# Both units of a pair take their wide products first, then their narrow ones

## The chip, the cores and the metric

The kernel runs on one core of a Trainium2 chip. The metric is the device time of one execution in microseconds (us). The kernel before takes 2759.12 us, the median of three runs (2756.93 to 2760.2).

## The reference

Two transformer blocks, one after the other, on one sequence of 256 tokens with 2048 features, all in float32. What matters here are the large products with weights; cut down they are:

```
proj = rmsnorm(x) @ w_in            # X, Y, G (gates), q, k, v: 2048 deep
mix  = sigmoid(g_rnn) * (y_rnn @ w_rnn_proj) + sigmoid(g_attn) * (y_att @ w_attn_proj)
x    = x + rmsnorm(mix @ w_out)
x    = x + rmsnorm(square(relu(rmsnorm(x) @ w_mlp_up)) @ w_mlp_down)     # 2048 -> 8192 -> 2048
# second block
proj = rmsnorm(x) @ w_in_2
x    = x + concat(three kinds of attention) @ w_out_2
u    = causal depthwise conv of width 3 over rmsnorm(x) @ w_up_2          # 2048 -> 2 * 5632
x    = x + (silu(g) * a) @ w_down_2                                       # a, g are the halves of u
out  = rmsnorm(x)
```

Between them lie a gated linear recurrence, a sliding window attention, and the three kinds of attention of the second block.

## The kernel before, in words

Activations lie transposed: features on the 128 partitions, the 256 tokens along the free side. A product is cut into **units** of 128 output features. One unit reads a 1 MB block of weights, 128 x 2048 float32, that is 16 blocks of 128 x 128. Each float32 operand is split into a high part, rounded to the fast matmul format (fp32r), and a low part, the rest. For each of the 16 weight blocks TensorE runs two products:

- a **wide** one, 512 columns: the high part of the weight times [high | low] of the activation, into the whole of a PSUM bank;
- a **narrow** one, 256 columns: the low part of the weight times the high activation, added into the second half of that bank.

Two units make a **pair**: slot s = 0 uses PSUM bank 0 and weight slots 0 and 1, slot s = 1 uses bank 1 and weight slots 2 and 3. Each weight slot holds half a unit (8 blocks), as high and low part. There is one set of four such slots, so the weights of the next pair go where those of this pair were.

`whole_unit` (lines 657 to 669) runs one unit: 16 wide products (L663), then 16 narrow ones (L668). Its last narrow product on each half of the weights raises `half_done`. `product` (lines 758 to 790) runs a whole product as a loop over pairs, and `product_three` (732 to 756) the first product of a feed-forward layer, with a loop over pairs (L754) at its end. `product2` runs the down projections; it calls `whole_unit` too.

Who feeds and empties TensorE, each engine strictly in the order in which its program is written:

- SP loads the next 1 MB block into `w_raw` (L402) as soon as both low parts made from that buffer are ready.
- ACT rounds a half unit, `w_raw` to `w_hi` (L1298, in `half_hi`). It waits for `half_done` of the same slot one pair earlier.
- DVE makes the low part of that half, `w_raw` minus `w_hi` to `w_lo` (L1992, in `half_lo`), when `hi_ready` says so.
- ACT and DVE also empty the PSUM bank of each finished unit and work on what they took; `acc_free` tells TensorE that the bank is free. TensorE waits for it before the first wide product of the unit that takes the bank next.

The two kinds of work are interleaved by hand. `next_hi` and `next_lo` belong to the unit after the one that is emptied: behind unit 2i they are called for unit 2i+1, and behind unit 2i+1 for unit 2i+2. For the first feed-forward product the loops on ACT and on DVE are, in short:

```
ACT, for s in 0, 1:  next_hi(pair, s)      # two halves of unit 2i+1+s
                     hidden(2i + s)        # L1639, waits for relu_ready of unit 2i+s
DVE, for s in 0, 1:  next_lo(pair, s)      # two halves of unit 2i+1+s
                     merge_up(2i + s)      # L2003, waits for half_done, then acc_free += 1
                     up_part(2i + s - 1)   # L2519
                     relu_square(2i + s)   # L2527, raises relu_ready
```

In the other products the order is:

- MA (attention projection): DVE `next_lo`, merge (L2003), multiply (L2471, frees the bank), low part of the mix before (L2458), mix (L2475); ACT `next_hi`, sigmoid (L1591), rounded mix (L1593), which waits for the mix. MR is the same without the last step, and its bank is free after L2453.
- O (w_out): DVE `next_lo`, merge (L2003); ACT `next_hi`, square (L1354) and gain (L1357) of the merged unit.
- Y: ACT runs high half 0 of the next unit, L1507, the copy of the finished unit (L1499), high half 1, then the gelu (L1503), which waits for DVE's L2333. DVE runs low half 0, the scan (L2325), L2320, the join that frees the bank (L2329), low half 1, L2333, L2317, L2337.
- FU0 and FU1 (w_up_2): ACT `next_hi`, silu (L1916) or L1920 of the pair before, the copy of the finished unit (L1912); DVE `next_lo`, L2909 or L2913 of the pair before, then per unit the join that frees the bank (L2919), L2921 and the convolution (L2922 to L2924).
- B2: DVE `next_lo`, merge (L2003).

The products and their numbers of units, in order: X 16, Q 18, Y 16, G 32, MR 16, MA 16, O 16, UP0 32, DN0 32, UP1 32, DN1 32, C2 12, B2 8, A2 12, FU0 44, FD0 32, FU1 44, FD1 32, with smaller ones between.

Of the kernel before, what the change touches and what calls it, by code (L numbers as in the profile page):

```python
# [25 lines left out]
P = 128  # L26
S = 256
# [7 lines left out]
HALF = SUB // 2  # L35
# [20 lines left out]
U0, N_UNITS, T0 = {}, 0, {}  # L56
# [65 lines left out]
def split_sizes(n):  # L122
    return (n // 2 + n % 2, n // 2)
# [8 lines left out]
def program(nc, dram):  # L132
    with ExitStack() as ctx:
# [20 lines left out]
        w_hi, w_lo = w2[:, :, 0, :], w2[:, :, 1, :]  # L154
# [99 lines left out]
        PS = ctx.enter_context(nc.psum_tensor("PS", [P, 8, 512], F32))  # L254

        def sem(name):
            return ctx.enter_context(nc.semaphore(name))
# [9 lines left out]
        hi_ready = sem("hi_ready")  # L267
        lo_ready = sem("lo_ready")
        half_done = sem("half_done")
        acc_free = sem("acc_free")  # L270
# [347 lines left out]
        def _(pe):  # L618
# [38 lines left out]
            def whole_unit(u, s, n0, n1, bank, rhs, k0, start, stop):  # L657

                sizes, offs = (n0, n1), (0, n0)
                for hf in range(2):  # L660
                    pe.wait_ge(hi_ready, 2 * u + hf + 1)
                    for k in range(sizes[hf]):
                        pe.matmul(PS[:, bank, :], w_hi[:, 2 * s + hf, k * P:(k + 1) * P],  # L663
                                  rhs[:, k0 + offs[hf] + k].rearrange("p a b -> p (a b)"), start=start and hf + k == 0, stop=False)
                for hf in range(2):
                    pe.wait_ge(lo_ready, 4 + 2 * u + hf + 1)
                    for k in range(sizes[hf]):
                        mm = pe.matmul(PS[:, bank, S:2 * S], w_lo[:, 2 * s + hf, k * P:(k + 1) * P],  # L668
                                       rhs[:, k0 + offs[hf] + k, 0, :], start=False, stop=stop and hf == 1 and k == n1 - 1)
                    mm.then_inc(half_done, 1)  # L670

            def first_pair(name, rhs, ready, norm, n_hi, bank):

                u, pair = U0[name], [(0, 0), (1, 1)]
                pe.wait_ge(acc_free, T0[name] + 2)

                def follow(k):
                    if norm is not None:
                        add_square(norm, k)
                    pe.wait_ge(ready[0], ready[1] + k + 1)  # L680

                def high(s, hf, k):
                    c = HALF * hf + k
                    pe.matmul(PS[:, bank + s, :], w_hi[:, 2 * s + hf, k * P:(k + 1) * P], rhs[:, c].rearrange("p a b -> p (a b)"),
                              start=c == 0, stop=False)

                def low_part(s, hf, k):
                    c = HALF * hf + k
                    return pe.matmul(PS[:, bank + s, S:2 * S], w_lo[:, 2 * s + hf, k * P:(k + 1) * P], rhs[:, c, 0, :],
                                     start=False, stop=c == NC_D - 1)  # L690

                pe.wait_ge(hi_ready, 2 * u + n_hi)
                for k in range(HALF):
                    follow(k)
                    for s in range(2):
                        high(s, 0, k)
                pe.wait_ge(lo_ready, 4 + 2 * u + n_hi)
                for s in range(2):
                    for k in range(HALF):
                        mm = low_part(s, 0, k)  # L700
                mm.then_inc(half_done, 1)
                pe.wait_ge(hi_ready, 2 * u + 4)
                pe.wait_ge(lo_ready, 4 + 2 * u + 4)
                for k in range(HALF):
                    follow(HALF + k)
                    for s in range(2):
                        high(s, 1, k)
                        mm = low_part(s, 1, k)
                mm.then_inc(half_done, 3)
# [22 lines left out]
            def product_three(name, n, rhs, ready, extra, banks, behind):  # L732

                u = U0[name]

                def unit(c, bank, evicted):
                    pe.wait_ge(acc_free, 2 + T0[name] + evicted)
                    half_unit(u + c, c % 2, 0, HALF, bank, rhs, 0, True, False)
                    half_unit(u + c, c % 2, 1, HALF, bank, rhs, HALF, False, True)

                first_three(name, rhs, ready, extra, banks)
                unit(3, banks[3], 0)
                unit(4, 0, 1)
                unit(5, 1, 2)
                done = 6
                for upto, then in behind:
                    for c in range(done, upto):
                        unit(c, c % 2, c - 1)
                    then()
                    done = upto  # L750
                if done == n:
                    return
                with pe.Fori(done // 2, n // 2) as i:
                    for s in range(2):  # L754
                        pe.wait_ge(acc_free, T0[name] + 2 * i + s + 1)
                        whole_unit(u + 2 * i + s, s, HALF, HALF, s, rhs, 0, True, True)

            def product(name, n, rhs, mid=None, peel=False, subs=SUB, ready=None, norm=None, first=0, wide=True, joint=0, behind=None, bank=0):

                n0, n1 = split_sizes(subs)

                def pair(i, fresh=False):
                    for s in range(2):
                        u = U0[name] + 2 * i + s
                        follow = ready if isinstance(i, int) and s == 0 else None
                        pe.wait_ge(acc_free, T0[name] + 2 * i + s + (0 if norm == 5 and follow else 1) - 2 * fresh)  # L770
                        if mid is None and not follow:
                            whole_unit(u, s, n0, n1, s, rhs, 0, True, True)
                            continue
                        half_unit(u, s, 0, n0, s, rhs, 0, True, False, follow, wide)
                        if mid is not None:
                            mid(i, s)
                        half_unit(u, s, 1, n1, s, rhs, n0, False, True, follow, wide)
                        if norm == 5 and follow:
                            sum_features(norm)

                if joint:
                    first_pair(name, rhs, ready, norm, n_hi=joint, bank=bank)
                    if behind:
                        behind()
                    if bank:
                        pair(1, fresh=True)
                elif peel or ready:
                    pair(0)
                with pe.Fori(2 if bank else 1 if peel or ready else first, n // 2) as i:
                    pair(i)  # L790
# [73 lines left out]
            def add_square(norm, c):  # L864

                if c == 0:
                    pe.wait_ge(std_ready, norm)
                    pe.wait_ge(ss_step, 2 + NC_D * norm)
                pe.wait_ge(sq_ready, NC_D * norm + c + 1)
                mm = pe.matmul(PS[:, 7, 0:S], ones[:], tmp[c % 2][:, 0:S], start=c == 0, stop=c == NC_D - 1)  # L870
                mm.then_inc(ss_step if c < NC_D - 1 else sums_ready, 1)
# [8 lines left out]
            with pe.Fori(0, 2) as bh:  # L880
                pe.wait_ge(xr_lo, 8 * bh + 8)
                for hx in range(4):
                    s, hf = hx // 2, hx % 2
                    u = U0["RG"] + 2 * bh + s
                    pe.wait_ge(lo_ready, 4 + 2 * u + hf + 1)
                    pe.wait_ge(rg_evac, 4 * bh + hx + 1)
                    for b in range(2):
                        for m in range(2):
                            acc = PS[:, 2 + 2 * hf + b, m * S:(m + 1) * S]
                            for kk in range(2):  # L890
# [5 lines left out]
                                mm = pe.matmul(acc, w1, r0, start=False, stop=kk == 1)  # L896
# [108 lines left out]
            for j in range(CMP_LEN):  # L1005
                for br in range(2):
                    lo, up = HD * br, HD * br + HD
                    mm = pe.matmul(PS[:, 2 + br, 0:KV_C * N_CMP], cw1[lo:up, j, :],
                                   kpe[lo:up].rearrange("p v n j -> p (v n) j")[:, :, j],
                                   start=j == 0, stop=j == CMP_LEN - 1)  # L1010
# [4 lines left out]
            for kv in range(KV_C):  # L1015
                mm = pe.matmul(PS[0:N_CMP, 7, kv * HD:(kv + 1) * HD], hid[:, 1, kv * N_CMP:(kv + 1) * N_CMP],
                               cw2[:, 1, :], start=True, stop=True)
# [7 lines left out]
            def turn2(bank, e, slot):  # L1025
                for b in range(3):
                    mm = pe.transpose(PS[:, bank, b * P:(b + 1) * P], sb2[:, e, slot, b * P:(b + 1) * P], ident)  # L1027
                return mm
# [140 lines left out]
            for k in range(4):  # L1169
# [10 lines left out]
                for g in range(2):  # L1180
                    mm = turn2(5 + g, e, g)
# [46 lines left out]
            for h in range(NC_D // 2):  # L1228
# [5 lines left out]
                for n, (j, k) in enumerate(steps):  # L1234
# [7 lines left out]
                    mm = pe.matmul(acc, w1, h_hi[:, 6 + k, :], start=False, stop=k == SUB_B - 1)  # L1242
# [1828 lines left out]
```

## Time and profile before

| what | value |
|---|---|
| median of three runs | 2759.12 us |
| the profiled execution's own time | 2759.8 us |
| its span, first to last instruction | 2758.0 us |
| granted TensorE clock, mean | 0.996 |
| TensorE matmul busy | 2718.9 us, 99% |
| weight loads busy | 2393.4 us, 87% |
| DVE busy | 1947.8 us, 71% |
| ACT busy | 1333.1 us, 48% |
| HBM, mean over the span | 185 GB/s |

Busy shares are means over all stages. Matmuls are pipelined, so that the record of one (391 ns for a wide one) is longer than the distance to the next. L663 is line 663 of the kernel. In the windows, a row gives the stretch (us from the span's start) and its length, then for TensorE's matmuls, its weight loads, DVE, ACT and POOL the busy time and the number of instructions, then the granted clock (1.00 is 2.4 GHz), the mean busy share of the DMA engines and GB/s. In a timeline, a row gives the start, the time from the first start to the last end of the instructions merged in it, the engine, the line, the operation, what it writes and reads, and their count; in brackets the idle time of that engine before it and what ended it.

### The profile page before, as it was taken

To read this page: it belongs to the slowest core of one execution; us is meant where nothing else is said; L and a number is where in the kernel's file an instruction comes from. 1 tells how busy PE (TensorE), PEld (TensorE's weight loads), DVE (VectorE), ACT (ScalarE), POOL (GpSimd) and SP (SyncE) were. 2 spreads that over 40 slices of the span, in tenths; PEclk is the share of its full clock that TensorE was granted. 3 is DMA by queue.
4 is the path that set the end of the run, shared out by engine and by line. 5 is a ranking of instruction groups with operands and counts; after the bars stand their busy time and mean duration, and the time that the engine had idled before them with its cause. 6 is when DMAs were issued, how large, how long until landed. Compare 5 with 4: busy or idle time off the path is not lost.

```text
span 2758.0 us, 49219 instructions
## 1 busy us (share of the span) xinstructions
PE 2718.9 (99%) x16376; PEld 2393.4 (87%) x16376; DVE 1947.8 (71%) x3026; ACT 1333.1 (48%) x2132; POOL 110.3 (4%) x206
## 2 busy tenths in 40 slices
PE   8999999999999999999999999999999999999998
PEld 7888988888888888888888898798988888888887
DVE  8788777777757764456655765866798875688855
ACT  6755555544454443334444444644654443444443
POOL 0000000001010000000000000100000000000000
PEclk9999999999999999999999999999999999999999
DMA  6454544445564556665554554444555555555554
GB/s 217 173 181 169 201 152 151 151 171 184 183 209 143 196 194 214 207 206 215 213 198 183 184 184 161 146 172 144 178 179 196 184 176 196 190 189 191 180 171 166
DMA packets 83165, 503.24 MB, mean 182 GB/s; under 512 B 9674, under 2 KB 17914, under 8 KB 31504
## 3 DMA queue, kind: packets, MB, share of 16 engines
q1 hardware_dynamic: 79824, 490.77, 50.7%
q0 software_dynamic: 3120, 11.14, 1.2%
q8 instruction: 48, 0.79, 0.1%
q10 hardware_dynamic: 144, 0.30, 0.0%
q14 instruction: 29, 0.24, 0.0%
HBM read 500.02 MB, written 10.55 MB: 185 GB/s over the span
## 4 chain that ended last, share of the span: by engine, by line
PE 93%; DVE 4%; ACT 1%; issue 1%; DMA 1%; DVEq 0%; ACTq 0%; SPq 0%
PE PS L663 40%; PE PS L668 21%; PE PS L634 13%; PE PS L638 7%; PE PS L836 1%; PE PS L837 1%; PE PS L838 1%; PE PS L651 1%; PE PS L652 1%; PE PS L653 1%; PE PS L727 1%; DVE w L1992 1%; PE PS L1027 1%; ACT w L1298 1%; PE PS L933 0%
## 5 line engine op out<-in xcount | busy, mean ns | idle before, releaser
L1992 DVE TENSOR_TENSOR w<-w_raw,w 128x1024 fp32r<-128x1024 f32 (+2 forms) x916 | 1037.9, 1168 | 348.3 <-ACT w L1298 345.9
L1298 ACT ACTIVATE w<-w_raw 128x1024 fp32r<-128x1024 f32 (+2 forms) x916 | 886.8, 1007 | 349.8 <-PE PS L668 224.5
L663 PE MATMUL PS<-h,w 128*128 128x512 f32 x1648 | 393.7, 391 | 0.0
L663 PE MATMUL PS<-u,w 128*128 128x512 f32 x1492 | 359.5, 391 | 0.0
L663 PEld LDWEIGHTS PS<-h,w 128*128 128x128 f32 x1648 | 303.0, 188 | 59.3 <-issue 0.4
L634 PE MATMUL PS<-h,w 128*128 128x512 f32 x1328 | 342.9, 400 | 0.8 <-ACT w L1298 0.8
L663 PE MATMUL PS<-f,w 128*128 128x512 f32 x1392 | 332.2, 391 | 0.0
L663 PEld LDWEIGHTS PS<-u,w 128*128 128x128 f32 x1492 | 273.0, 188 | 52.0
L663 PEld LDWEIGHTS PS<-f,w 128*128 128x128 f32 x1392 | 255.9, 188 | 49.5
L634 PEld LDWEIGHTS PS<-h,w 128*128 128x128 f32 x1328 | 238.9, 188 | 59.0 <-issue 13.8
L668 PEld LDWEIGHTS PS<-h,w 128*128 128x128 f32 x1648 | 211.3, 191 | 8.0
L668 PE MATMUL PS<-h,w 128*128 128x256 f32 x1648 | 213.8, 283 | 0.0
L668 PEld LDWEIGHTS PS<-u,w 128*128 128x128 f32 x1492 | 193.8, 191 | 8.7
L668 PE MATMUL PS<-u,w 128*128 128x256 f32 x1492 | 196.4, 283 | 0.0
L638 PEld LDWEIGHTS PS<-h,w 128*128 128x128 f32 x1328 | 180.9, 190 | 13.5
L638 PE MATMUL PS<-h,w 128*128 128x256 f32 x1328 | 184.6, 282 | 0.0
L668 PEld LDWEIGHTS PS<-f,w 128*128 128x128 f32 x1392 | 178.5, 191 | 6.8
L668 PE MATMUL PS<-f,w 128*128 128x256 f32 x1392 | 180.6, 283 | 0.0
L1912 ACT ACTIVATE low<-PS 128x256 f32<-128x256 f32 x88 | 33.9, 385 | 202.0 <-PE PS L668 202.0
L1639 ACT ACTIVATE u<-tmp 128x256 f32 (+1 forms) x64 | 26.7, 417 | 193.9 <-DVE tmp L2527 193.9
L2003 DVE TENSOR_REDUCE tmp<-PS 128x256 f32<-128x512 f32 x99 | 68.3, 690 | 46.8 <-PE PS L668 38.5
L663 PE MATMUL PS<-d,w 128*128 128x512 f32 x368 | 88.0, 391 | 0.6 <-ACT w L1298 0.6
(410 smaller groups left out, 3211.6 us busy)
## 6 DMA issues: line engine op xcount, KB each, us to landing
w_raw<-in_w_FU SPq DMA_DIRECT2D x88, 1024.0 KB, 4.8
w_raw<-in_w_UP SPq DMA_DIRECT2D x64, 1024.0 KB, 4.8
w_raw<-in_w_DN SPq DMA_DIRECT2D x64, 1024.0 KB, 4.9
w_raw<-in_w_FD SPq DMA_DIRECT2D x64, 704.0 KB, 4.1
w_raw<-in_w_G SPq DMA_DIRECT2D x32, 1024.0 KB, 4.8
w_raw<-in_w_Q SPq DMA_DIRECT2D x18, 1024.0 KB, 4.8
w_raw<-in_w_X SPq DMA_DIRECT2D x16, 1024.0 KB, 4.9
w_raw<-in_w_Y SPq DMA_DIRECT2D x16, 1024.0 KB, 4.8
```

What stands on the lines that cost most here:

```text
L634: pe.matmul(PS[:, bank, :], w0[:, k * P:(k + 1) * P], rhs[:, k0 + k].rearrange("p a b -> p (a b)"), start=start and k == 0, stop=False)
L638: mm = pe.matmul(PS[:, bank, S:2 * S], w1[:, k * P:(k + 1) * P], rhs[:, k0 + k, 0, :], start=False, stop=stop and k == n - 1)
L651: pe.matmul(acc, w0, r[:, 0, :], start=start and k == order[0], stop=False)
L652: pe.matmul(acc, w0, r[:, 1, :], start=False, stop=False)
L653: mm = pe.matmul(acc, w1, r[:, 0, :], start=False, stop=last)
L663: pe.matmul(PS[:, bank, :], w_hi[:, 2 * s + hf, k * P:(k + 1) * P], rhs[:, k0 + offs[hf] + k].rearrange("p a b -> p (a b)"), start=start a ...
L668: mm = pe.matmul(PS[:, bank, S:2 * S], w_lo[:, 2 * s + hf, k * P:(k + 1) * P], rhs[:, k0 + offs[hf] + k, 0, :], start=False, stop=stop and ...
L727: pe.matmul(PS[:, banks[n], :], w0, rhs[:, c].rearrange("p a b -> p (a b)"), start=c == 0, stop=False)
L1298: act.activation(w_hi[:, 2 * s + hf, 0:n * P], w_raw[:, s, off * P:(off + n) * P], ACT.Copy)\
L1912: act.activation(low[:, s, :], PS[:, s, S:2 * S], ACT.Copy).then_inc(low_ready, 1)
L1992: tt(w_lo[:, slot, 0:n * P], w_raw[:, s, off * P:(off + n) * P], w_hi[:, slot, 0:n * P].bitcast(F32), ALU.subtract).then_inc(lo_ready, 1)
L2003: return dve.tensor_reduce(out, PS[:, s, :].rearrange("p (a b) -> p b a", a=2), AX.X, ALU.add)
```

## The change

A new function `whole_pair` runs both units of a pair together: the 16 wide products of unit 2i into bank 0, the 16 wide ones of unit 2i+1 into bank 1, then the 16 narrow ones of unit 2i and the 16 narrow ones of unit 2i+1. The waits are those of before, each in front of the same products: `acc_free` before a unit's first wide product, `hi_ready` before 8 wide ones, `lo_ready` before 8 narrow ones. `half_done` is raised four times, by the last narrow product of each half. No other engine's program is changed.

It is called in `product`, except for X, for products with other work between their halves (`mid`: Q) and for a first pair that follows its input piece by piece (`ready`), and in the loop of `product_three`. `product2` and the products written out by hand (G, C2, A2 and others) stay as they were. The pairs that change are: Y 8, MR 8, MA 8, O 3, UP0 9, UP1 16, B2 4, FU0 21, FU1 22, in all 99 pairs.

```
+            def whole_pair(name, i, rhs):
+
+                for s in range(2):
+                    pe.wait_ge(acc_free, T0[name] + 2 * i + s + 1)
+                    for hf in range(2):
+                        pe.wait_ge(hi_ready, 2 * (U0[name] + 2 * i + s) + hf + 1)
+                        for k in range(HALF):
+                            pe.matmul(PS[:, s, :], w_hi[:, 2 * s + hf, k * P:(k + 1) * P],
+                                      rhs[:, HALF * hf + k].rearrange("p a b -> p (a b)"), start=hf + k == 0, stop=False)
+                for s in range(2):
+                    for hf in range(2):
+                        pe.wait_ge(lo_ready, 4 + 2 * (U0[name] + 2 * i + s) + hf + 1)
+                        for k in range(HALF):
+                            mm = pe.matmul(PS[:, s, S:2 * S], w_lo[:, 2 * s + hf, k * P:(k + 1) * P],
+                                           rhs[:, HALF * hf + k, 0, :], start=False, stop=hf == 1 and k == HALF - 1)
+                        mm.then_inc(half_done, 1)
...
                 with pe.Fori(done // 2, n // 2) as i:
-                    for s in range(2):
-                        pe.wait_ge(acc_free, T0[name] + 2 * i + s + 1)
-                        whole_unit(u + 2 * i + s, s, HALF, HALF, s, rhs, 0, True, True)
+                    whole_pair(name, i, rhs)
...
                 def pair(i, fresh=False):
+                    if name != "X" and mid is None and not (isinstance(i, int) and ready):
+                        whole_pair(name, i, rhs)
+                        return
                     for s in range(2):
```

## Rows read from the trace of the kernel before

**Rows 1.** The page, busy time, share of the span and instructions of each engine.
```profile
PE 2718.9 (99%) x16376; PEld 2393.4 (87%) x16376; DVE 1947.8 (71%) x3026; ACT 1333.1 (48%) x2132; POOL 110.3 (4%) x206
```

**Rows 2.** Windows, stretch and its length, busy us by engine, clock: UP1, then nine stages.
```profile
1200.55:1378.69 178.14, 178.14 (x1027) 157.45 (x1026) 118.00 (x157) 74.78 (x95) 8.38 (x16) 1.00 0.59 209
sum 1104.29, PE 1104.29 PEld 975.37 DVE 857.04 ACT 519.48 POOL 23.86; mean PE 122.70 PEld 108.37 DVE 95.23 ACT 57.72 POOL 2.65
```

**Rows 3.** Timeline of TensorE in UP1: one unit, then parts of two groups.
```profile
1300.75 3.82 PE L663 MATMUL PS<-h,w 128*128 128x512 f32 x16
1304.41 2.08 PE L668 MATMUL PS<-h,w 128*128 128x256 f32 x16
...
1302.82 1.75 PE L663 MATMUL PS<-h,w 128*128 128x512 f32 x7
...
1304.76 1.60 PE L668 MATMUL PS<-h,w 128*128 128x256 f32 x12
```

**Rows 4.** Timeline of UP1, DVE and ACT after the unit that ended at 1300.92.
```profile
1300.95 0.69 DVE L2003 TENSOR_REDUCE tmp<-PS 128x256 f32<-128x512 f32 x1 [0.32 <-PE PS L668]
...
1302.45 0.42 ACT L1639 ACTIVATE u<-tmp 128x256 f32 x1 [3.25 <-DVE tmp L2527]
1302.87 2.01 ACT L1298 ACTIVATE w<-w_raw 128x1024 fp32r<-128x1024 f32 x2
1303.96 2.36 DVE L1992 TENSOR_TENSOR w<-w_raw,w 128x1024 fp32r<-128x1024 f32 x2 [1.65 <-ACT w L1298]
```

**Rows 5.** Timeline of O's start: TensorE has waited for ACT.
```profile
750.01 2.01 ACT L1298 ACTIVATE w<-w_raw 128x1024 fp32r<-128x1024 f32 x2
...
751.21 0.93 PE L663 MATMUL PS<-d,w 128*128 128x512 f32 x3 [0.56 <-ACT w L1298]
```

**Rows 6.** Timeline of MA: DVE's merge and ACT's rounded mix.
```profile
689.69 0.69 DVE L2003 TENSOR_REDUCE tmp<-PS 128x256 f32<-128x512 f32 x1
...
691.63 0.42 ACT L1593 ACTIVATE d<-tmp 128x256 f32 x1 [3.00 <-DVE tmp L2475]
```

**Rows 7.** Timeline of Y, DVE from a low half over the join to the gelu.
```profile
270.92 1.23 DVE L1992 TENSOR_TENSOR w<-w_raw,w 128x1024 fp32r<-128x1024 f32 x1 [0.52 <-ACT w L1298]
...
272.98 0.42 DVE L2329 TENSOR_TENSOR tmp<-PS,tmp 128x256 f32<-128x256 f32 x1
...
274.45 0.42 DVE L2333 TENSOR_TENSOR tmp<-tmp,rstd_g 128x256 f32<-128x256 f32 x1
...
274.90 0.42 ACT L1503 ACTIVATE tmp<-tmp 128x256 f32<-128x256 f32 x1 [2.49 <-DVE tmp L2333]
```

**Rows 8.** Timeline of O, after the unit that ended at 768.15.
```profile
768.31 0.69 DVE L2003 TENSOR_REDUCE qy<-PS 128x512 f32 x1
...
769.94 2.00 ACT L1298 ACTIVATE w<-w_raw 128x1024 fp32r<-128x1024 f32 x2
```

**Rows 9.** Timeline of FU1, after the unit that ended at 2412.34.
```profile
2412.46 0.39 ACT L1912 ACTIVATE low<-PS 128x256 f32<-128x256 f32 x1 [1.85 <-PE PS L668]
...
2412.91 0.43 DVE L2919 TENSOR_TENSOR tmp<-PS,low 128x256 f32<-128x256 f32 x1
...
2415.67 2.35 DVE L1992 TENSOR_TENSOR w<-w_raw,w 128x1024 fp32r<-128x1024 f32 x2
...
2417.94 0.42 DVE L2913 TENSOR_TENSOR u<-tmp,u 128x256 f32 x1
```

**Rows 10.** Timeline of MR, after the unit that ended at 605.69.
```profile
606.63 0.43 DVE L2453 TENSOR_TENSOR gates<-tmp 128x256 f32 x1
```

**Rows 11.** Timeline of the starts of FD0 and FD1.
```profile
2254.24 1.65 PE L634 MATMUL PS<-u,w 128*128 128x512 f32 x6 [1.13 <-ACT w L1298]
...
2624.71 2.93 PE L634 MATMUL PS<-u,w 128*128 128x512 f32 x6 [2.55 <-ACT w L1298]
```

**Rows 12.** Windows (columns as in rows 2): UP0's first products, and the start of FD1.
```profile
841.00:849.00 8.00, 6.23 (x34) 5.20 (x35) 7.90 (x16) 3.91 (x10) 0.00 (x0) 1.00 0.02 8
...
2624.70:2628.10 3.40, 3.39 (x11) 2.81 (x11) 3.29 (x4) 1.94 (x3) 0.00 (x0) 0.54 0.17 28
```

## The prediction

> **What bounds the kernel now.** I read the busy shares first: TensorE is busy 99% of the span, DVE 71%, ACT 48% [rows 1]. The page's chain of waits says the same, 93% of it being TensorE. Then I read windows over the changed stages: together they last 1104.29 us and TensorE is busy in all of it; in UP1 DVE is busy 118.00 of 178.14 us, ACT 74.78 [rows 2]. So TensorE's own stream sets the time there, and the question is whether the new order keeps it fed. The timeline gives the stream: a unit is 3.65 us of wide products (1300.75 to 1304.41), then 1.91 us of narrow ones, 5.57 us in all, a pair 11.13 us [rows 3].
>
> **Part 1, fewer changes of width.** Inside a group 7 wide products take 1.75 us, 12 narrow ones 1.60. Taking off one record (0.39 and 0.28), the distances are 0.227 and 0.120 us, so 16 and 16 would take 5.545 us where a unit takes 5.57 [rows 3]. The change between widths costs some 0.022 us a unit. A pair now has it once: 99 pairs x 0.022 = 2.2 us gained, if nothing else moves.
>
> **Part 2, the signals come late.** This decides. Call e the moment when unit 2i's result is complete. The last narrow product starts 0.12 before the next group and its record is 0.28, so e is 0.16 after its group's end. Before, unit 2i+1 (5.57 us) still lay between, and the next pair began 5.41 us after e. Now only the 16 narrow products of unit 2i+1 do (1.92 us), and it should begin 1.76 us after e. Call that due time T. The second unit's first wide product is due at T + 3.65 (before: 5.57 after T). `half_done` for the two weight slots of unit 2i comes at e - 0.96 and e.
>
> But ACT and DVE run in written order, and in most stages the work on the finished unit stands ahead of the next rounding. Each such chain is longer than 1.76 us. I work out two waits a pair: A, ahead of the pair, and B, ahead of its second unit. Terms used throughout:
> - A high half takes ACT 1.05 us, and DVE starts 0.04 later (1302.87 to 1303.96) [rows 4]. Two take 2.01, so that the next ACT instruction starts 0.09 before the record of the last ends.
> - Two low halves keep DVE 2.27 us (2415.67 to 2417.94) [rows 9].
> - A starved TensorE: the high half ended at 750.01 + 1.05 = 751.06, the product started at 751.21, and three took 0.93 in place of 0.84. I take 0.24 us [rows 5].
>
> *UP0, UP1 (25 pairs).* ACT must do L1639 of unit 2i before the high half of unit 2i+2. A: merge 0.03 after e (1300.95 against 1300.92), L1639 1.50 later [rows 4], 0.33 for it, 1.05, 0.24: 3.15, less 1.76 = 1.39. B starts with that high half, whose end is 0.24 before the pair begins: -0.24 + 0.04 + 2.27 (low halves ahead of unit 2i+1's merge) + 1.50 + 0.33 + 1.05 + 0.24 = 5.19, less 3.65 = 1.54. The first pair of each stage has no B: 25 x 1.39 + 23 x 1.54 = 70.2 us.
>
> *MA (8).* From the merge to L1593 is 1.94 us [rows 6], and it starts 0.11 after e. A: 0.11 + 1.94 + 0.33 + 1.05 + 0.24 - 1.76 = 1.91. B, as above with 1.94 for 1.50: 1.98. 8 x 1.91 + 7 x 1.98 = 29.1 us. O's first units need the last mix piece by piece: 1 us more, an estimate (bounds 0 and 2).
>
> *Y (8).* Here the bank is late. High half at e - 0.86, 1.05, 0.04; from the low half to the join 2.06 (270.92 to 272.98) [rows 7]; join 0.42, 0.24: 2.95, so A = 1.19. From one join to the next: 1.47 to L2333, 0.45 to the gelu [rows 7], 0.33, 1.05, 0.04, 2.06: 5.40, so B = 1.75. The last pair hands over to V, which uses other banks: 7 x 2.94 = 20.6 us.
>
> *O (3).* From merge to high half 1.63 us, merge 0.16 after e [rows 8]. A = 0.16 + 1.63 + 1.05 + 0.24 - 1.76 = 1.32; B = -0.24 + 0.04 + 2.27 + 1.63 + 1.05 + 0.24 - 3.65 = 1.34. 3A + 2B = 6.6 us.
>
> *FU0, FU1 (43).* Bank 0 is free in time: copy 0.12 after e, join 0.45 later, 0.43, 0.24: 1.24. Bank 1 isn't: after the join of unit 2i come its convolution (2.76 from 2412.91 to 2415.67), two low halves 2.27, L2913 0.34, the join 0.43, 0.24 [rows 9]. From e that is 0.12 + 0.45 + 2.76 + 2.27 + 0.34 + 0.43 + 0.24 = 6.61, against 1.76 + 3.65 = 5.41: B = 1.20. 41 x 1.20 = 49.2 us. The silu chain of the last pair is some 2.7 us later for the same reason, and FD0 and FD1 already wait for it, 1.13 and 2.55 us [rows 11]: 5.4 us more. FD0's gap then passes the 2.55 us after which FD1's products ran at half clock (0.54 over 3.4 us) [rows 12]: 1.7 us more.
>
> *MR (8), B2 (4).* MR frees bank 0 at 606.63 + 0.43, 1.37 us after the unit's end at 605.69 [rows 10]; with 0.24 that is 1.61 of 1.76. For bank 1: 1.28 to the start of the low halves, 2.27, 0.33, 1.24 and 0.24 make 5.36 of 5.41. No wait, but nothing to spare. B2 has only a merge: 0.12 + 0.69 + 0.24 = 1.05. I take 0; the upper bound is 0.3 a pair, 4 us.
>
> The weight transfers stay hidden: in UP1 unit 2i+1's low halves end some 7.5 us into a pair that now lasts 14.1, and its buffer is next read 3.9 us into the pair after, 10 us later.
>
> **Sum.** 70.2 + 29.1 + 1 + 20.6 + 6.6 + 49.2 + 5.4 + 1.7 - 2.2 = 181.6 us. On the profiled execution's 2759.8 us that is 2941.4; the median of the runs is 0.7 lower, so I say 2941 us. Some 120 waits stand in the sum; 0.3 us off on each is 37 us, so its own range is 2895 to 2975. A pair should take 14.1 us in UP and Y, 15.0 in MA, 12.3 in FU, 11.1 in MR and B2.
>
> **Rival 1, the clock falls.** Two waits of 1.2 to 2 us in 14 us could make TensorE's clock drop to 1.2 GHz again and again. For it: after 2.55 us idle the next 3.4 us had 0.54 of full clock. Against: in UP0's first products TensorE is busy 6.23 of 8.00 us, 78%, at full clock [rows 12]; UP would be at 11.1 of 14.1, 79%, MA at 74%. One drop of 3.4 us costs at most 1.7 us of work; behind A it would mostly fill wait B. So count one behind each B: MA and Y only, 14 x 1.7 = 24, giving 2965; all 80 waits B of the sum, 136, giving 3077.
> The Trainium skill ("TensorE: Matmul & The Clock Gate", A second HAM failure mode: psum-queue depth-cycling) tells of a kernel whose short idles between groups of matmuls, one per turn of PSUM banks, made the clock swing between its two levels and cost throughput; by that rule the price of this rival would be due. The trace does not bear it out at 78% busy with gaps about 1 us long, and has no stage with gaps of 1.5 to 2 us.
>
> **Rival 2, the queues give more.** If ACT's instruction behind the wait were not held, the high halves would follow `half_done` alone, and only the bank waits remain: Y 20.6, FU 49.2 and the 7.1 at FD, less 2.2: 75 us, 2834. Against: L1639 held ACT idle for 3.25 us and the high half came 0.42 after it [rows 4].
>
> **Rival 3, the other side: not slower.** Eviction keeps within the narrow group, as in MR and B2, and only part 1 is left: 2759.1 - 2.2 = 2756.9. It decides at 1.52 us from e to the last signal for A and 5.17 for B; the rows give 2.7 to 3.4 and 6.4. It would need the chains of four stages to be half as long.
>
> **How the numbers follow.** The forecast has 0.80, rival 1 0.12, rival 2 0.05, rival 3 0.03. The range 2885 to 2990 takes the forecast's own range and the cheap end of rival 1; the dear end, rival 2 and rival 3 are left out. A measurement of this kernel tells 0.2% (5.5 us) from no change: slower 0.97, the same 0.02, faster 0.01.
>
> **What would show it.** In the timeline of UP1: TensorE idle some 1.4 us before each group of wide products into bank 0, released by ACT's L1298, and 1.5 us before those into bank 1; L1298 directly behind L1639. In Y and FU TensorE is released by DVE's L2329 and L2919. MR and B2 without gaps at 11.1 us a pair. A mean clock of 0.99 or more; below 0.97 it is rival 1. The prediction is wrong if UP1 stays near 178 us (about 223 expected) or FU1 near 245 (270).

## The result, and the profile after

The kernel after takes 2947.06 us, the median of four runs (2944.88 to 2948.79); the kernel before, on the same chip, 2758.02 us (2756.61 to 2760.2). The ratio is 1.068, with a 95% interval from 1.0668 to 1.0693: slower by some 189 us, against 181.6 in the forecast. The profiled execution after has a span of 2946.2 us. Only the line numbers of the kernel moved: L1298 of before is L1316 after, L1992 is L2010, L2003 is L2021, L2329 is L2347, L2919 is L2937, L1639 is L1657. `whole_pair`'s wide products are L679, its narrow ones L685.

The page of after, first the busy shares (the counterpart of [rows 1]), then the chain that ended last:

```profile
PE 2759.7 (94%) x16376; PEld 2393.6 (81%) x16376; DVE 1941.8 (66%) x3026; ACT 1326.4 (45%) x2132; POOL 110.3 (4%) x206
...
PE 72%; DVE 13%; issue 7%; ACT 5%; DVEq 1%; DMA 1%; ACTq 1%; SPq 0%
```

TensorE was 93% of that chain before and is 72% now; DVE and ACT, whose busy times are within 7 us of those before [rows 1], have come onto it. What TensorE waits for, in the view of waits (us in total, times, longest):

```profile
PE PS L679 <- ACT w L1316: 82.2, 66, 1.8
PE PS L679 <- DVE tmp L2937: 35.4, 40, 0.9
PE PS L679 <- DVE tmp L2347: 17.0, 14, 1.6
...
PE PS L634 <- ACT w L1316: 8.7, 5, 4.1
```

The first three lines are 120 waits in front of wide products, 66 for a rounding and 54 for a join that frees a bank. The kernel before has one such wait in front of its wide products, 0.6 us at O's start [rows 5]. Windows over six stages of after, columns as in [rows 2] (UP1, MA, Y, MR, FU0, FU1):

```profile
1289.80:1513.05 223.25, 186.89 (x1027) 157.18 (x1025) 114.40 (x156) 73.79 (x95) 8.38 (x16) 1.00 0.49 167
679.39:799.00 119.61, 96.34 (x512) 80.97 (x512) 66.63 (x98) 37.76 (x58) 0.00 (x0) 0.97 0.40 140
242.88:351.60 108.72, 91.75 (x504) 77.53 (x503) 70.70 (x121) 45.01 (x74) 0.00 (x0) 1.00 0.43 152
587.66:677.00 89.34, 89.34 (x514) 78.63 (x512) 62.23 (x86) 41.93 (x66) 9.26 (x19) 1.00 0.50 177
2149.23:2407.00 257.77, 240.05 (x1350) 205.75 (x1349) 201.35 (x336) 110.93 (x169) 0.00 (x0) 1.00 0.48 169
2534.27:2802.75 268.48, 250.75 (x1411) 214.92 (x1410) 205.66 (x342) 114.32 (x173) 0.00 (x0) 1.00 0.49 169
```

UP1 takes 223.25 us where it took 178.14 [rows 2]. MR is the exception: TensorE is busy in all of its 89.34 us. The timeline of one pair in UP1 (DVE, ACT and TensorE), the counterpart of [rows 3] and [rows 4]:

```profile
1313.07 0.69 DVE L2021 TENSOR_REDUCE tmp<-PS 128x256 f32<-128x512 f32 x1 [3.55 <-PE PS L685]
...
1314.56 0.42 ACT L1657 ACTIVATE u<-tmp 128x256 f32 x1 [6.48 <-DVE tmp L2545]
1314.88 1.99 ACT L1316 ACTIVATE w<-w_raw 128x1024 fp32r<-128x1024 f32 x2
1315.95 2.36 DVE L2010 TENSOR_TENSOR w<-w_raw,w 128x1024 fp32r<-128x1024 f32 x2 [1.52 <-ACT w L1316]
...
1315.97 3.96 PE L679 MATMUL PS<-h,w 128*128 128x512 f32 x16 [1.03 <-ACT w L1316]
1318.23 0.68 DVE L2021 TENSOR_REDUCE tmp<-PS 128x256 f32<-128x512 f32 x1
...
1319.72 0.42 ACT L1657 ACTIVATE u<-tmp 128x256 f32 x1 [2.85 <-DVE tmp L2545]
1320.14 2.01 ACT L1316 ACTIVATE w<-w_raw 128x1024 fp32r<-128x1024 f32 x2
...
1321.25 3.94 PE L679 MATMUL PS<-h,w 128*128 128x512 f32 x16 [1.32 <-ACT w L1316]
```

Follow it downwards: merge at 1313.07, L1657 1.49 us later, the high half 0.32 behind it, and TensorE starts 1.09 after that. Then DVE has the two low halves first (1315.95), so the merge of unit 2i+1 comes only at 1318.23, and the same chain ends at 1321.25. TensorE begins its second unit 5.28 us after its first, where 3.65 would do: 1.63 for wait B with the slow first products behind wait A.

The last matmul starts 188.2 us later than before. By the starts of the same products in both profiles this is made up of: Y +20.7; the hand-over from MR to MA +2.6; MA +31.5; O +7.5 with its start; from O to UP0 +1.7; UP0 +24.7; UP1 +45.1; the small products between C2 and B2 -1.6; B2 +1.2; FU0 +23.2; FD0's start +3.9; FU1 +23.5; FD1's start +3.6; the rest are shifts under 0.4 us.

### The profile page after: what moved, and what is told of

Read it like the earlier page. It is cut to its first block, busy times and chain, and to the rows that moved or that the text cites. A ratio compares the mean times of both kernels' runs of the same rounds, so it can differ in the third digit from the quotient of the medians.

```text
span 2946.2 us, 49219 instructions
## 1 busy us (share of the span) xinstructions
PE 2759.7 (94%) x16376; PEld 2393.6 (81%) x16376; DVE 1941.8 (66%) x3026; ACT 1326.4 (45%) x2132; POOL 110.3 (4%) x206
## 4 chain that ended last, share of the span: by engine, by line
PE 72%; DVE 13%; issue 7%; ACT 5%; DVEq 1%; DMA 1%; ACTq 1%; SPq 0%
PE PS L679 15%; PE PS L663 13%; PE PS L634 12%; PE PS L685 7%; PE PS L668 7%; PE PS L638 6%; ACT w L1316 3%; DVE w L2010 3%; DVE tmp L2021 1%; DVE tmp L2937 1%; PE PS L854 1%; PE PS L855 1%; PE PS L856 1%; PE PS L651 1%; DVE tmp L2941 1%
## 5 line engine op out<-in xcount | busy, mean ns | idle before, releaser
L2010 DVE TENSOR_TENSOR w<-w_raw,w 128x1024 fp32r<-128x1024 f32 (+2 forms) x916 | 1037.9, 1168 | 367.5 <-ACT w L1316 365.0
L1316 ACT ACTIVATE w<-w_raw 128x1024 fp32r<-128x1024 f32 (+2 forms) x916 | 886.0, 1006 | 405.7 <-PE PS L668 139.9
L679 PE MATMUL PS<-h,w 128*128 128x512 f32 x1440 | 354.8, 400 | 97.2 <-ACT w L1316 77.9
L679 PEld LDWEIGHTS PS<-h,w 128*128 128x128 f32 x1440 | 266.4, 189 | 175.3 <-ACT w L1316 99.6
L679 PE MATMUL PS<-f,w 128*128 128x512 f32 x1376 | 332.2, 394 | 35.5 <-DVE tmp L2937 35.4
L634 PE MATMUL PS<-h,w 128*128 128x512 f32 x1328 | 342.8, 400 | 0.8 <-ACT w L1316 0.8
L679 PEld LDWEIGHTS PS<-f,w 128*128 128x128 f32 x1376 | 252.4, 188 | 102.1 <-ACT w L1316 49.4
L634 PEld LDWEIGHTS PS<-h,w 128*128 128x128 f32 x1328 | 238.9, 188 | 59.0 <-issue 14.5
L638 PEld LDWEIGHTS PS<-h,w 128*128 128x128 f32 x1328 | 181.0, 190 | 13.5
L638 PE MATMUL PS<-h,w 128*128 128x256 f32 x1328 | 184.7, 282 | 0.0
L685 PEld LDWEIGHTS PS<-h,w 128*128 128x128 f32 x1440 | 178.7, 192 | 3.5
L685 PE MATMUL PS<-h,w 128*128 128x256 f32 x1440 | 179.6, 283 | 0.0
L685 PEld LDWEIGHTS PS<-f,w 128*128 128x128 f32 x1376 | 170.8, 192 | 3.3
L2021 DVE TENSOR_REDUCE tmp<-PS 128x256 f32<-128x512 f32 x99 | 68.0, 687 | 158.2 <-PE PS L685 149.8
L685 PE MATMUL PS<-f,w 128*128 128x256 f32 x1376 | 171.8, 283 | 0.0
L1657 ACT ACTIVATE u<-tmp 128x256 f32 (+1 forms) x64 | 26.6, 416 | 267.9 <-DVE tmp L2545 267.9
L679 PE MATMUL PS<-d,w 128*128 128x512 f32 x352 | 83.3, 392 | 4.3 <-ACT w L1316 4.3
```

Of the source, the lines that this page charges most:

```text
L634: pe.matmul(PS[:, bank, :], w0[:, k * P:(k + 1) * P], rhs[:, k0 + k].rearrange("p a b -> p (a b)"), start=start and k == 0, stop=False)
L638: mm = pe.matmul(PS[:, bank, S:2 * S], w1[:, k * P:(k + 1) * P], rhs[:, k0 + k, 0, :], start=False, stop=stop and k == n - 1)
L679: pe.matmul(PS[:, s, :], w_hi[:, 2 * s + hf, k * P:(k + 1) * P], rhs[:, HALF * hf + k].rearrange("p a b -> p (a b)"), start=hf + k == 0, s ...
L685: mm = pe.matmul(PS[:, s, S:2 * S], w_lo[:, 2 * s + hf, k * P:(k + 1) * P], rhs[:, HALF * hf + k, 0, :], start=False, stop=hf == 1 and k = ...
L1316: act.activation(w_hi[:, 2 * s + hf, 0:n * P], w_raw[:, s, off * P:(off + n) * P], ACT.Copy)\
L2010: tt(w_lo[:, slot, 0:n * P], w_raw[:, s, off * P:(off + n) * P], w_hi[:, slot, 0:n * P].bitcast(F32), ALU.subtract).then_inc(lo_ready, 1)
```

## The experiments

Ratios are to the kernel before, with their 95% intervals. The edits are shown shortened, and the comments in them are explanations. The first four change the kernel after in one stage. With whole_pair kept, each puts one thing elsewhere in ACT's or DVE's order, so that one of the named waits should go.

**ACT's hidden work one unit later in UP.** L1639 of unit 2i+s-1 in place of 2i+s, behind the high halves.

```
 for s in range(2):
     next_hi(U0[f"UP{hx}"] // 2 + i, s, n)
-    hidden(2 * i + s, s)
+    if not (isinstance(i, int) and i == 0 and s == 0):
+        hidden(2 * i + s - 1, 1 - s)
```

> The kernel after, with one edit on ACT in UP0's changed pairs and UP1: the rounding of a hidden block (L1639 of the kernel before) is done one unit later, so that it no longer stands between the end of a unit and the high halves of the next pair. Theory of the late signals: both waits A (1.39 us) and B (1.54 us) of a pair go, since the high halves then wait for half_done alone; pairs of 11.1 us in UP1 in place of 14.06, 25 x 1.39 + 23 x 1.54 = 70 us less than the kernel after: about 2877 us. Rival (the new order of the matmuls costs TensorE itself, by its banks or weight loads, and the waits only show it): pairs stay near 14 us, 2940 us or more.

Measured: 2878.03 us, ratio 1.0433 (1.0416 to 1.0451). Its waits:

```profile
PE PS L679 <- DVE tmp L2942: 35.4, 40, 0.9
PE PS L679 <- ACT w L1316: 28.0, 20, 1.8
PE PS L679 <- DVE tmp L2352: 16.9, 14, 1.6
```

46 of the 66 waits for ACT are gone, and with them 69 us; the pairs of UP1 all take 11.113 us. The wide and narrow products are in the new order still, so it isn't the order that costs time there but what ACT has ahead of the high half.

**DVE's low halves last in UP.** The low halves of unit 2i+2 stand behind the merge of unit 2i+1.

```
+next_lo(U0[f"UP{hx}"] // 2 + i, 0, n)
 for s in range(2):
-    next_lo(U0[f"UP{hx}"] // 2 + i, s, n)
     unit(2 * i + s, s)
+next_lo(U0[f"UP{hx}"] // 2 + i, 1, n)
```

> The kernel after, with one edit on DVE in UP0's changed pairs and UP1: the low halves of the next pair's first unit are made behind the merge of this pair's second unit, not ahead of it. Theory: A and B are two separate chains. A (1.39 us) doesn't hold these low halves and stays; B loses 2.27 us and goes: pairs of 12.5 us in UP1, 23 x 1.54 = 35 us less than the kernel after: about 2912 us. Rival (one cause for both waits): both go or both stay, 2877 or 2947 us.

Measured: 2910.92 us, ratio 1.0556 (1.0539 to 1.0574). Pairs of UP1 take 12.41 to 12.45 us, the second unit starts 3.76 to 3.80 us after the first. Wait A stands, wait B is gone, and with it 23 of the 66 waits for ACT: the two low halves ahead of the second merge are what made B.

**The join before the low halves in FU.**

```
+conv_join(i, 0)                # L2919, frees bank 0
 conv(i, 0)
-next_lo(U0[name] // 2 + i, 1, n)
 if not first:
     hidden_lo(i - 1)
+conv_join(i, 1)                # L2919, frees bank 1
+next_lo(U0[name] // 2 + i, 1, n)
 conv(i, 1)
```

> The kernel after, with one edit on DVE in FU0 and FU1: the join that frees bank 1 is done ahead of the low halves of the next pair's first unit, not behind them. Theory: 2.27 us leave the chain of 6.61 us, so the wait for the bank (1.20 us) goes. But the low halves are later, so is the load of the next weights, and the high half of the second unit then comes some 0.7 us late in every other pair: pairs of 11.1 and 11.8 us in turn, 41 x 0.84 = 34 us less than the kernel after: about 2912 us. If the wait for the bank went and nothing took its place it would be 2898 us; if the bank wasn't the cause, 2947 us.

Measured: 2916.22 us, ratio 1.0572 (1.0555 to 1.059). Its waits:

```profile
PE PS L679 <- ACT w L1316: 89.1, 84, 1.8
PE PS L679 <- DVE tmp L2347: 17.0, 14, 1.6
```

The line for the join, 35.4 us, is gone, and ACT's has 18 waits more. ACT's timeline in FU1 says where they come from:

```profile
2579.46 2.01 ACT L1316 ACTIVATE w<-w_raw 128x1024 fp32r<-128x1024 f32 x2 [2.03 <-DMA w_raw<-in_w_FU]
...
2590.43 2.01 ACT L1316 ACTIVATE w<-w_raw 128x1024 fp32r<-128x1024 f32 x2 [1.03 <-DMA w_raw<-in_w_FU]
```

The low halves are later now, so `w_raw` is free later, and in every other pair the rounding of the second unit waits for its 1 MB too long: pairs of some 11.2 and 11.8 us in turn. The bank of the second unit was the wait in FU: its 40 waits are gone, and the two stages are 33 us shorter. The next limit behind it is the load.

**ACT's rounded mix one unit later in MA.**

```
-act.wait_ge(mix_ready, c + 1)
-act.activation(d_hi[:, c, :], tmp[4 + s][:, 0:S], ACT.Copy).then_inc(mix_hi, 1)
+if not isinstance(i, int) or i + s:
+    round_mix(c - 1, 1 - s)    # the same two, for the unit before
```

> The kernel after, with one edit on ACT in MA: the rounding of the mix is done one unit later. Theory: A and B of MA go but for 0.1 us, pairs of 11.2 us in place of 14.94; 8 x 1.9 + 7 x 2.0 = 28 to 30 us less than the kernel after, and without gaps of 2 us the two spells of half clock in MA (3.4 us each, 1.4 to 1.6 us lost by each) go too: about 2916 us. Rival (the clock alone makes MA's loss): 2944 us.

Measured: 2917.26 us, ratio 1.058 (1.0562 to 1.0598). The pairs of MA take 11.11 to 11.17 us, apart from the first (12.84). At the start of that first one lies the hand-over that the forecast had missed: in this kernel, as in after, TensorE starts MA late, and some 3.4 us at half clock follow. The timelines of after around MA's start, TensorE's and DVE's:

```profile
673.01 3.99 PE L685 MATMUL PS<-d,w 128*128 128x256 f32 x32
679.39 9.15 PE L679 MATMUL PS<-h,w 128*128 128x512 f32 x32 [2.39 <-DVE h L2466]
```

```profile
675.21 0.69 DVE L2021 TENSOR_REDUCE tmp<-PS 128x256 f32<-128x512 f32 x1 [2.87 <-PE PS L685]
676.02 0.42 DVE L2471 TENSOR_TENSOR gates<-tmp 128x256 f32 x1
676.37 2.35 DVE L2010 TENSOR_TENSOR w<-w_raw,w 128x1024 fp32r<-128x1024 f32 x2
678.64 0.42 DVE L2466 TENSOR_TENSOR h<-qy,h  x1
```

MA's wide products read the low part of `y_att`; its last pieces come from L2466 behind the low halves, which the late merge has put off.

**whole_pair in MR and B2 alone**: as the kernel after, but the other products keep the order of before.

```
-if name != "X" and mid is None and not (isinstance(i, int) and ready):
+if name in ("MR", "B2") and not (isinstance(i, int) and ready):
     whole_pair(name, i, rhs)
     return
```

> The kernel before with whole_pair only in MR and B2, where the pairs stay at 11.1 us. Theory: nothing is lost within the pairs; the hand-over from MR to MA costs 2.4 to 2.7 us (MA's first products need DVE's last low parts of y_att, which now come late), B2's first pair 1.2 us, and 12 changes of width less give back 0.3 us: about 2761.5 us, 0.13% above before. The rival, my forecast, that the new order costs nothing where eviction is short, expects 2757.8 us.

Measured: 2764.21 us, ratio 1.0018 (1.0009 to 1.0027). Pairs of MR at 11.12 to 11.15 us, but the hand-over as in after:

```profile
654.75 1.00 PE L685 MATMUL PS<-d,w 128*128 128x256 f32 x7
658.14 5.52 PE L663 MATMUL PS<-h,w 128*128 128x512 f32 x16 [2.39 <-DVE h L2468]
```

2.5 us for the wait, 1.7 for MA's first wide products, mostly at half clock (16 take 5.52 us here, 3.82 at full clock [rows 3]), 1.1 for B2's first pair: 5.3 us of the 5.5 by which its last matmul is later. The expectation had the wait and B2, and lacked the clock. In B2's first pair the second unit waits 0.9 us for its rounding: ACT has two table loads of 1.28 us and smaller work ahead of it there, which the old order's 5.57 us between the units had hidden and 3.65 us don't. Even in the two stages with the shortest eviction the new order costs time.

**whole_pair in UP alone, without its waits**: in the kernel before, whole_pair in UP0's loop and in UP1, with ACT's shift of the first experiment.

> The kernel before with whole_pair only in UP0's loop and UP1, and ACT's hidden work put one unit later there, so that neither wait stands. It shows what the new order is worth where nothing starves. Theory: 25 pairs of 11.113 in place of 11.134 us, 0.5 us less: 2757.7 us, which can't be told from before. The rival, that fewer changes of width give more than the 0.02 us a pair seen so far (a change costing tens of ns in each unit), expects 2 us or more less.

Measured: 2757.64 us, ratio 0.9996 (0.9987 to 1.0005). Every pair of UP1 takes 11.113 us in place of 11.134. So 0.021 us a pair is all that fewer changes of width give, and where nothing starves the new order can't be told from the old one. No version with whole_pair that beats the kernel before came out of these runs.

**A load on ACT, in both orders.** A table load keeps ACT busy for 1.28 us. It was put behind each L1639 in the loops of UP0 and UP1, first in the kernel before, then in after.

```
 next_hi(U0[f"UP{hx}"] // 2 + i, s, n)
 hidden(2 * i + s, s)
+act.preload_act_table(ACT.Sqrt)
```

> The kernel before, with an activation table load on ACT (about 1.28 us of ACT's time) behind each L1639 in the loops of UP0 and UP1, ahead of the next high half. In the old order a unit's next high half has about 2.2 us to spare, so my theory (what counts is how many us the evictor's chain has between a unit's end and the bank or weight slot being due) expects no change: 2758 us, pairs of 11.13 us in UP1. The rival, that the old order has no more room than the new one and ACT's load as such costs time, expects what the same load costs in the new order, some 60 us.

> The same table load of 1.28 us in the same place in the kernel after. Theory: both waits of a pair lie on ACT's chain, so each grows by 1.28 us: 24 waits ahead of a pair and 22 ahead of a second unit, 59 us, and some 2 us at the hand-overs: about 3008 us, pairs of 16.6 us in UP1, the gaps 2.7 and 2.8 us. The rival, that one of the two waits is something else than ACT's chain, expects half of it, 2977 us. If gaps of 2.7 us make the clock fall in each pair, 1 to 3 us a pair more, 3030 to 3080 us.

Measured: in before 2801.86 us, ratio 1.0153 (1.0138 to 1.0169), where no change was expected: a miss. In after 3020.08 us, ratio 1.0944 (1.0927 to 1.0961), pairs of some 16.8 us for 16.6. Of the 12 us above the expectation some 4 are half clock in UP, in pairs of 18.1 and 19.7 us, and 3 are two spells more in MA; most of the rest is that the waits grew by 1.31 and 1.40 us, not by 1.28. The timeline of the kernel before with the load, UP1:

```profile
1300.92 0.68 DVE L2004 TENSOR_REDUCE tmp<-PS 128x256 f32<-128x512 f32 x1
...
1302.40 0.42 ACT L1639 ACTIVATE u<-tmp 128x256 f32 x1 [2.84 <-DVE tmp L2528]
...
1302.84 1.28 ACT L1645 ACT_TABLE_LOAD   x1
1304.13 2.00 ACT L1298 ACTIVATE w<-w_raw 128x1024 fp32r<-128x1024 f32 x2
1305.22 2.36 DVE L1993 TENSOR_TENSOR w<-w_raw,w 128x1024 fp32r<-128x1024 f32 x2 [2.95 <-ACT w L1298]
1305.24 3.96 PE L663 MATMUL PS<-h,w 128*128 128x512 f32 x16 [0.75 <-ACT w L1298]
1307.50 0.69 DVE L2004 TENSOR_REDUCE tmp<-PS 128x256 f32<-128x512 f32 x1
```

From merge to merge (1300.92 to 1307.50) nothing waits for TensorE: the merge has no idle time before it. High half to low half 1.09 us, low halves to merge 2.28, merge to L1639 1.48, L1639 and the load to the next high half 1.73: ACT and DVE turn in a ring of 6.58 us a unit. Without the load it is 5.3, against 5.57 for a unit. The old order's room was thus not the 2.26 us between e + 3.15 and e + 5.41, but some 0.3, and it stood in [rows 4]: DVE was idle for 0.32 us ahead of the merge. The load exceeds it by 1.01 us a unit. There are 48 loads, of which the first few of each stage meet more room; 44.5 us more between the last matmuls are 44 of them.

Two more runs test this ring, with the same load ahead of L1639, where ACT waits anyway.

> The kernel before with the same table load of 1.28 us, as often and on the same engine as in before_up_load, but ahead of L1639 and not behind it. There ACT stood idle for 3.25 us a unit, waiting for DVE. My theory of the miss in before_up_load: ACT and DVE form a ring (two high halves, 1.09 us later two low halves, the merge, 1.48 us to L1639, the next high halves), which takes 5.31 us a unit against 5.57 of TensorE, so that the load behind L1639 made it 6.59. Ahead of L1639 the load is hidden by the wait: 2758 us, pairs of 11.13 us in UP1. The rival, that a table load costs time in itself (by its transfer, or by what it does to the instructions around it), expects some 2802 us again.

> The same in the kernel after: the load of 1.28 us ahead of L1639, where ACT was idle for 6.48 us (first unit of a pair) and 2.85 us (second). Theory: no change, 2947 us, pairs of 14.06 us in UP1, since neither wait runs through ACT's time ahead of L1639. The rival, that ACT's load as such costs time in the new order, expects some 3020 us.

Measured: 2757.9 us, ratio 0.9999 (0.9989 to 1.0008), and 2946.98 us, ratio 1.0692 (1.0674 to 1.071), against 1.068 for after. The load itself costs nothing in either order; behind L1639 it lies in the ring, ahead of it it doesn't. Wait B of the forecast is the same ring, measured against 3.65 us in place of 5.57: the second unit of a pair starts 5.28 us after the first in after, and 6.58 us after it with the load in the ring, the very period of the old order with the load.

**The clock in MA.** Two runs: the load of 1.28 us behind MA's rounded mix, and after once more, unchanged.

```
 act.activation(d_hi[:, c, :], tmp[4 + s][:, 0:S], ACT.Copy).then_inc(mix_hi, 1)
+act.preload_act_table(ACT.Sigmoid)
```

> The kernel after with the table load of 1.28 us behind the rounded mix (L1593 of the kernel before) in MA. It makes MA's gaps 3.2 and 3.3 us long. Theory for the waits: +1.28 on each of 15 and 1 us at the hand-over to O, 20 us: 2967 us, pairs of 17.5 us where the clock stays. For the clock: 2 to 4 spells of 3.4 us at half clock stood in MA with gaps of 2.0 us; a spell behind the first wait of a pair is filled by the second, one behind the second wait costs 1.6 us. One in each pair there would make 10 us more, 2977; none at all 2964.

> The kernel after once more, unchanged, for the clock in MA: two spells at half clock in its first profile, none to four in the kernels that share its MA. If the spells are a matter of the execution and not of the program, they lie elsewhere or are of another number this time, with MA 0 to 6 us shorter or longer; if of the program, they lie at 680.7 and 745.6 us again.

Measured: 2966.11 us, ratio 1.0753 (1.0735 to 1.0771), pairs of 17.7 us; and 2949.5 us in one run. Windows of single pairs of MA (the clock is the third column from the end). After, an undisturbed pair and a disturbed one:

```profile
723.61:738.56 14.95, 11.68 (x65) 9.83 (x65) 8.89 (x14) 5.33 (x9) 0.00 (x0) 1.00 0.40 140
738.56:755.13 16.57, 13.30 (x64) 10.98 (x65) 8.88 (x14) 5.32 (x9) 0.00 (x0) 0.90 0.36 127
```

After once more, three neighbours:

```profile
693.14:709.69 16.55, 13.27 (x64) 10.95 (x65) 8.81 (x14) 5.33 (x9) 0.00 (x0) 0.90 0.36 127
709.69:726.25 16.56, 13.29 (x64) 10.96 (x65) 8.89 (x14) 5.33 (x9) 0.00 (x0) 0.90 0.37 127
726.25:741.22 14.97, 11.70 (x65) 9.83 (x65) 8.89 (x14) 5.33 (x9) 0.00 (x0) 1.00 0.41 140
```

With the load in MA, two neighbours:

```profile
712.40:731.72 19.32, 13.29 (x65) 10.98 (x65) 8.90 (x14) 8.04 (x11) 0.00 (x0) 0.90 0.29 109
731.72:749.43 17.71, 12.99 (x64) 10.82 (x64) 8.88 (x14) 8.02 (x11) 0.00 (x0) 0.92 0.34 118
```

The program of after had one disturbed pair beside MA's first in one profile and three in the other, in other places. With ACT's shift in MA, where these idle times are gone, no pair behind the first has a spell. So the spells come with the idle times, and the execution decides where they fall. Where in the pair a spell falls decides its price. In the pair that starts at 731.72 it lies at the beginning, slows the first wide group, and wait B shrinks by as much: 17.71 us, the length of undisturbed pairs. In the one at 712.40 it lies in the second wide group, with no wait behind it to fill: 1.6 us more. Seven spells lie in MA there, the last at its very end, and only the first pair and this one are longer for them.

## Why the prediction was right

- **Part 1.** Forecast 0.022 us a unit. The unstalled pair is 11.113 us for 11.134: 0.021 a pair, the size that was given. Right, and worth nothing.
- **UP0 and UP1.** Forecast 70.2 us, less 0.55 for part 1; measured 24.7 + 45.1 = 69.8. Pairs of 14.06 us for 14.1. Of the 2.95 us above 11.11, B is 1.63 and A the other 1.32 (1.54 and 1.39 forecast). One run took away both, by ACT's order, another B alone, by DVE's. Rival 2 is out: ACT was idle for 6.48 us ahead of L1657, and the high half started 0.32 behind it.
- **Y.** 20.6 forecast, 20.7 measured, released by L2347 (the join) 14 times, as forecast.
- **MA.** 29.1 forecast, 31.5 measured. The waits give pairs of 14.94 us for 15.0, with A 1.76 and B 2.05 (1.91 and 1.98 forecast; the merge starts 0.03 after e, not the 0.11 of the forecast, which no row gives). The rest is half clock, 1.4 us in the first pair and 1.6 in the fifth (738.56 to 755.13). The same program once more had three of the latter. Rival 1 had one drop behind each B of MA and Y, 14 in all, at 1.7 us each; its price was right, its number was 1 and 3 in the two profiles of after.
- **O.** 1 + 6.6 forecast, 7.5 measured.
- **FU0 and FU1.** 49.2 forecast, less 0.9; measured 23.2 + 23.5 = 46.7, released by L2937 40 times; steady pairs of 12.30 us, as forecast. The count was 41.
- **FD0 and FD1.** 5.4 + 1.7 = 7.1 forecast, 3.9 + 3.6 = 7.5 measured, and the closeness is in part luck. The late chain was sized at 2.7 us for each start; it made 2.4: the gap grew by 1.6 (from 1.13 to 2.73 and from 2.55 to 4.14 us), and TensorE lost 0.8 ahead of it, where it now waits for a low half. Half clock cost 1.5 at FD0 (from 2414.7 us), where 1.7 was forecast, and another 1.2 at FD1, where it lasted 6.8 us in place of 3.4 and nothing was forecast. In three of the other profiles with the same gap FD0 had no spell, so that this term isn't the program's alone either.
- **MR and B2.** No wait within MR's pairs, as forecast; B2's first pair has one of 0.9 us. The term of 0 is the one that failed: the forecast looked at the pairs and not at what MR hands over. Measured 2.6 us at MA's start and 1.2 in B2's first pair. That is 3.8 of the bound of 4 that was given for it, but for another reason, so that the bound held by luck.
- Not foreseen and not tested: 1.7 us between O and UP0 (0.8 to 1.3 in the other profiles with the same O), and the products between C2 and B2, 1.6 us shorter (their spell at half clock was 6.8 us in place of 10.2).
- **The transfers** stayed hidden: none of TensorE's waits in the changed stages names a load. ACT waits for one in FU, 0.8 us a pair, ahead of a rounding that the bank then outlasts; it is the limit that the third experiment met.

The sum was 181.6 for 188.2 us. On the side of the 6.6 that lacked stand 2.6 for the missed hand-over, 3.0 for the clock in MA, 1.7 for the start of UP0 and 1.2 for B2; against them stand 1.5 for FU and 1.6 for the products ahead of B2. The forecast's own range was added up wrong: 37 us to either side of 2941 gives 2904 to 2978, not 2895 to 2975; the measured time lies within both. What the forecast had wrong without harm is the room of the old order: it reasoned from TensorE's due time alone (5.41 us after e against 3.15), and the load on ACT showed the ring of ACT and DVE, 5.3 of 5.57 us, as the tighter limit.

## What to carry to other kernels

Grouping the products of two units moves the ends of the first one towards its successor's start (here from 5.41 to 1.76 us) and puts the two starts of units 3.65 and 7.5 us apart in place of 5.57 twice; so list for each stage what engines do between the end of a unit and the bank or slot being free, and compare it with the smaller distance. Compute the ring of the feeding engines as well (rounding, low half, merge, hidden work), since its period is a limit of its own, and an idle time of 0.3 us ahead of one of its members was all the room there was here. And look past the changed stages' own pairs: a result that was handed over just in time behind the last unit is the first to be late.

## What the runs showed of the hardware

- In MA, with idle times of only 1.5 and 1.8 us in each pair of 14.9 us, the clock fell to half behind one of these waits once in one profile of after and three times in the other, four times in the run with ACT's shift in UP. It never fell in Y (0.9 and 1.6 us, nine profiles) or UP (1.0 and 1.3 us, six profiles). A single idle time of 2.39 us at MA's start was followed by half clock in nine profiles of ten. The Trainium skill ("TensorE: Matmul & The Clock Gate", Why this matters for your kernels) asks for no gaps over some 3 us between bursts of matmuls; here shorter ones were enough, repeated as in MA or single as at its start. Its section on psum-queue depth-cycling describes the swing between the two levels; MA agrees with it, UP and Y don't.
- With idle times of up to 2.7 us twice in each pair (the load in after's UP) the clock was lower in most pairs, 0.91 over 15 of them. It cost little, because most spells lay ahead of wait B; in UP1 one pair of the fifteen was longer for it, 19.67 us. Windows of that kernel, one pair and then all fifteen behind the first:

```profile
1345.63:1362.42 16.79, 13.29 (x65) 10.96 (x65) 7.35 (x11) 7.41 (x9) 0.52 (x1) 0.90 0.41 141
...
1328.80:1583.70 254.90, 195.80 (x960) 162.08 (x960) 110.25 (x151) 111.19 (x121) 7.86 (x15) 0.91 0.41 139
```

- In after's UP1 the high half starts 0.32 us behind the start of L1657 at wait A, which is 0.10 before the record of L1657 ends, and 0.42 behind it at wait B. With a table load of 1.28 us between them both are 1.73, so that 1.40 and 1.31 are added; that is why the loaded pairs are 2.7 and not 2.56 us longer.
